# Output projection moved two segments behind in a hybrid decoder layer, with pass one of VectorE, ScalarE and GpSimd reordered around it

**Profiler page.** How to read it: one execution, slowest core, us unless ns; L and a number is a source line. 1 busy time by engine, 2 the same in 40 slices (tenths; PEclk the granted TensorE clock), 3 DMA queues, 4 the chain that set the end, 5 groups by cost and what they waited for, 6 DMA issues and landing times.

```text
span 791.5 us, 11495 instructions; the slowest of 8 cores (785.0 to 791.5 us)
## 1 busy us (share of the span) xinstructions
PE 726.0 (92%) x3690; PEld 361.5 (46%) x3690; DVE 507.3 (64%) x760; ACT 370.7 (47%) x617; POOL 301.6 (38%) x316
## 2 busy tenths in 40 slices
PE   1778796897889999999999999999999999999995
PEld 1335342443444455555555555555555444444442
DVE  2346959686878888878878888888877042222222
ACT  3369674866565555555555555555554021101111
POOL 6046437554556545345344334344346011000000
PEclk9999898999979999999999999999999999999998
DMA  9979259562997315550551341241235833332321
GB/s 197 144 213 196 73 143 223 102 159 67 180 208 195 111 49 80 80 81 2 79 81 15 41 54 19 36 54 22 32 54 88 195 132 134 107 107 106 107 81 53
DMA packets 77212, 81.14 MB, mean 103 GB/s; under 512 B 31712, under 2 KB 61792, under 8 KB 77152
## 3 DMA queue, kind: packets, MB, share of 16 engines
q1 hardware_dynamic: 41424, 55.99, 25.6%
q0 software_dynamic: 35728, 24.42, 22.9%
HBM read 78.66 MB, written 19.32 MB: 124 GB/s over the span
## 4 chain that ended last, share of the span: by engine, by line
PE 77%; DVE 6%; DMA 5%; issue 5%; ACT 3%; POOL 2%; DVEq 0%; POOLq 0%; ACTq 0%; SPq 0%
PE ps L884 33%; PE ps L940 22%; PE ps L878 10%; PE ps L862 7%; PE ps L813 4%; DMA sb_arena<-w_in 4%; DVE sb_arena L1249 3%; ACT sb_arena L961 3%; POOL sb_arena L625 1%; DVE sb_arena L1231 1%; DVE sb_arena L1197 1%; DMA sb_xa<-xp 1%; ACT L961 1%; DMA sb_vecs<-vecs 1%; POOL sb_H L595 1%
## 5 line engine op out<-in xcount | busy, mean ns | idle before, releaser
L1329 DVE SCALAR_TENSOR_TENSOR sb_arena<-ps,sb_vecs,sb_arena 128x832 f32<-128x832 f32 (+4 forms) x384 | 284.5, 772 | 63.8 <-ACT sb_arena L961 53.7
L884 PE MATMUL ps<-sb_H,sb_xa 128*128 128x418 bf16 (+1 forms) x1536 | 274.6, 339 | 0.3 <-issue 0.3
L961 ACT ACTIVATE sb_arena<-ps,sb_vecs 128x832 f32<-128x832 f32 (+6 forms) x184 | 162.4, 892 | 167.5 <-PE ps L884 136.3
L884 PEld LDWEIGHTS ps<-sb_H,sb_xa 128*128 128x128 bf16 x1536 | 150.2, 98 | 122.8 <-issue 0.7
L650 POOL TENSOR_TENSOR sb_arena<-sb_arena 128x832 bf16<-128x832 f32 (+1 forms) x72 | 125.1, 1738 | 192.0 <-ACT sb_arena L961 156.6
L961 ACT ACTIVATE sb_arena<-sb_arena 128x832 f32<-128x832 f32 (+5 forms) x126 | 102.8, 831 | 184.7 <-DVE sb_arena L1384 157.2
L813 PE MATMUL ps<-sb_H,sb_arena 128*128 128x448 bf16 (+4 forms) x480 | 100.1, 372 | 9.2 <-ACT sb_arena L961 6.0
L562 POOL TENSOR_SCALAR sb_stats<-sb_stats 128x1 f32<-128x1 f32 x51 | 15.8, 311 | 228.1 <-ACT sb_arena L961 226.7
L878 PE MATMUL ps<-sb_H,sb_xa 128*128 128x512 bf16 x384 | 86.6, 379 | 0.0
L1384 DVE TENSOR_TENSOR sb_arena<-ps,sb_arena 128x1024 f32<-128x1024 f32 x17 | 20.8, 1223 | 92.3 <-PE ps L940 92.3
L940 PE MATMUL ps<-sb_arena 128*128 128x512 bf16 x340 | 78.9, 379 | 0.0
(11 more groups left out here) (84 smaller groups left out, 527.2 us busy)
## 6 DMA issues: line engine op xcount, KB each, us to landing
sb_xa<-ffn_up POOLq DMA_DIRECT2D x24, 512.0 KB, 7.9
x1s<-sb_arena SPq DMA_DIRECT2D x17, 512.0 KB, 5.4
sb_arena<-x1s SPq DMA_DIRECT2D x17, 512.0 KB, 4.2
y<-sb_arena SPq DMA_DIRECT2D x17, 512.0 KB, 2.9
sb_xa<-xp SPq DMA_DIRECT2D x16, 512.0 KB, 7.5
sb_arena<-xp SPq DMA_DIRECT2D x16, 512.0 KB, 5.0
sb_arena<-ffn_down POOLq DMA_DIRECT2D x5, 512.0 KB, 11.1
sb_arena<-w_in POOLq DMA_DIRECT2D x2, 1024.0 KB, 26.5
```

Of the source, the lines that this page charges most:

```text
L884: ins = e.matmul(bk[:, SLOT_AT + n0 * i:SLOT_AT + n0 * i + UP_N[i]], lhsT=wt[:, kc, :], rhs=H[:, kc, c0 + n0 * i:c0 + n0 * i + UP_N[i]], s ...
L961: return e.activation(out=out, in_=in_, func=func, **kw)
L1329: e.scalar_tensor_tensor(out=o_, in0=i_, scalar=vcol(V_FCW, a * 48 + ch), in1=o_, op0=ALU.mult, op1=ALU.add).then_inc(s["v_ut"], 1)
```

**Old kernel.**

| what | value |
|---|---|
| time, median of 3 runs | 794.09 us (792.08 to 794.17) |
| the profiled execution's own time | 793.03 us |
| its span on the slowest core | 791.5 us |
| busy share of the span: TensorE, VectorE, ScalarE, GpSimd | 92%, 64%, 47%, 38% |
| start of zx on TensorE, segments 1, 2, 3, 4 | 68.91, 114.55, 159.59, 204.45 us |
| start of the up projection on TensorE | 241.95 us |
| TensorE busy from 250 to 290 us, and from 345 to 700 us | 39.31 of 40, 355.00 of 355 us |

**Task.**

```python
h = rmsnorm(x, norm1_g)
z = h @ w_in                                  # 1024 -> 1536: zx, zg, zp of 512 each
xc = causal_dwconv(zx, w=4)
r, i = sigmoid(xc @ wa + ba), sigmoid(xc @ wx + bx)      # per head
a = exp(-8 * r * softplus(-lam))
hl = scan(h[t] = a[t] * h[t-1] + sqrt(1 - a[t]**2) * (i * xc)[t])
mixed = concat(hl * gelu(zg), pool_mixer(zp))  # the pool: means over windows of 2, 4, 8, 16
x = x + mixed @ w_out
u = causal_dwconv(rmsnorm(x, norm2_g) @ ffn_up, w=3)     # 1024 -> 6144
x = x + (gelu(u_gate) * u_val) @ ffn_down
y = rmsnorm(x, final_g)                        # and the new states
```

**Modification.** The output projection runs two segments behind: segment k projects the tiles of k-2, its first tile between zp and the pool's products, the rest behind zg; the tiles of segment 3 follow the loop. The gate products move from GpSimd to VectorE, behind each chunk's scan, and the squares go: ScalarE makes the squared decay with a second Exp of twice the scale. The terms of the FFN state move to VectorE. The norms of pass one move ahead of the recurrence in VectorE's list, and ahead of the pool's partial sums in GpSimd's. In segment 0 zg comes after the gates, the next tiles are loaded before the third part of w_in, and the decay and root of segment 0 are done in segment 1. Tiles 6 and 7 of the first norm use the second norm's buffers.

```diff
 # PSUM banks: as TensorE's order below
 # TensorE
-        for c in P_ORD:                       # segment 0
-            w_in_mm(k, 4 + c)
-        w_in_mm(k, 8); w_in_mm(k, 9)
-        n1_turn(n1[0]); w_in_mm(k, 10); n1_turn(n1[1]); w_in_mm(k, 11)
...
                     for c in P_ORD:
                         w_in_mm(k, 4 + c)
+                    for j in o[:1]:
+                        w_out_mm(k - 2, j)
                     for c in P_ORD:
                         pool_mm(k, c)
                     gates_mm(k)
                     for i in range(8, 12):
                         w_in_mm(k, i)
-                    w_out_mm(k - 1, o[0])
-                    w_out_mm(k - 1, o[1])
-                    w_out_mm(k - 1, o[2])
-                    if len(o) == 4:
-                        w_out_mm(k - 1, o[3])
+                    for j in o[1:]:
+                        w_out_mm(k - 2, j)
+                for j in O_OF[NSEG - 2]:
+                    w_out_mm(NSEG - 2, j)
 # GpSimd
-                        half_sums(k, P_ORD[:3])
-                        for j in left[1:]:
-                            rstd2(j)
                         for j in n1[2:]:
                             rstd1(j)
-                        for c in range(4):
-                            mix(k - 1, c)
-                    squares(k)
+                        half_sums(k, P_ORD[:3])
+                        for j in left_of(k):
+                            rstd2(j)
+                        for j in now[:1]:
+                            rstd2(j)
 # ScalarE
+                        act(a2[c][:, 0:L], tr[c][:, 0:L], AF.Exp, scale=dcol(D_H2C, c), bias=dcol(D_H2C, c)).then_inc(s["a_exp"], 1)
                         act(tr[c][:, 0:L], tr[c][:, 0:L], AF.Exp, scale=dcol(D_HC, c), bias=dcol(D_HC, c)).then_inc(s["a_exp"], 1)
...
+                    if k == 1:
+                        decay(0)
+                        root(0)
+                    zp_out(k, P_ORD[0])
...
 # VectorE
+                    for c in c2:                  # end of recurrence
+                        q.wait_ge(s["pe_win"], 12 * (k + 1) + (4 if k + 1 < NSEG else 0))
+                        q.wait_ge(s["a_gz"], 4 * k + c + 1)
+                        e.tensor_tensor(out=H[:, c, col:col + L], in0=a2[c][:, 0:L], in1=gz[c][:, 0:L], op=ALU.mult).then_inc(s["v_mix"], 1)
...
-                        recurrence(k - 1, (0, 1))
-                        for j in left[1:]:
-                            n2_xn(j)
-                        recurrence(k - 1, (2, 3))
-                        f1(k)
                         for j in n1[2:]:
                             n1_xn(j)
-                        x1_add(o[0])
-                        x1_add(o[1])
-                        n2_xn(o[0])
+                        recurrence(k - 1, (0,))
+                        for j in o[:1]:
+                            x1_add(j)
+                        for c in range(1, 4):
+                            recurrence(k - 1, (c,))
+                        for j in left_of(k) + now[:1]:
+                            n2_xn(j)
+                        f1(k)
...
+                    for j in o[1:]:
+                        x1_add(j)
+                    for j in now[1:]:
+                        n2_xn(j)
```

More of the change, by code:

```diff
@@ L183, in ut, with o_of, now_of @@
         return UT0[up_no(pr, si)] + n
+    def o_of(k):
+        return O_OF[k - 2] if k >= 2 else ()
     def left_of(k):
-        return O_OF[k - 2][-2:] if k >= 2 else ()
+        return O_OF[k - 3][-1:] if k >= 3 else ()
+    def now_of(k):
+        return o_of(k) if k == NSEG - 1 else o_of(k)[:-1]
     bank_no, freed_by = {}, []
@@ L472, in _ @@
                 q.wait_ge(s["in_win1"], 16)
+                for j in N1_OF[1]:
+                    load_xa(j)
                 e.dma_start(out=stpool.rearrange("p a b c -> p (a b c)"), in_=stpool_d[:, :]).then_inc(s["in_stpool"], 16)
                 q.wait_ge(s["in_win2"], 16)
-                for j in N1_OF[1]:
-                    load_xa(j)
                 e.dma_start(out=sth.rearrange("p a b -> p (a b)"), in_=sth_d[:, :]).then_inc(s["in_sth"], 16)
@@ L480, in _, with to_h, to_h1 @@
                     load_xb(j)
[L481 to L491, removed]
-                        load_xb(j + 3)
[L493 to L497, removed]
+                def to_h(j):
+                    turn_n2(j)
+                    if j + 3 < NTILES:
+                        load_xb(j + 3)
+                def to_h1(j):
+                    turn_n1(j)
+                    if j + 4 < NTILES:
+                        load_xa(j + 4)
+                for k in range(NSEG):
+                    o = o_of(k)
+                    now = now_of(k)
+                    if k == 0:
+                        for j in N1_OF[1]:
+                            load_xa(j + 4)
+                    elif k + 1 < NSEG:
+                        for j in N1_OF[k + 1][2:]:
+                            to_h1(j)
+                    for j in left_of(k):
+                        to_h(j)
+                    for j in o[:1]:
+                        spill_x1(j)
+                    for j in now[:1]:
+                        to_h(j)
+                    if k + 2 < NSEG:
+                        for j in N1_OF[k + 2][:2]:
+                            to_h1(j)
+                    if k == NSEG - 2:
                         q.wait_ge(s["v_n1xn"], NTILES)
@@ L502, in _ @@
                         e.dma_start(out=hc.rearrange("p a b c -> p (a b c)"), in_=stffn_d[:, :]).then_inc(s["in_stffn"], 16)
-                    for j in o:
+                    for j in o[1:]:
                         spill_x1(j)
[L505 to L509, removed]
+                    for j in now[1:]:
+                        to_h(j)
+                for j in O_OF[NSEG - 2] + O_OF[NSEG - 1]:
+                    spill_x1(j)
+                    to_h(j)
                 q.wait_ge(s["p_olc"], 4)
@@ L651, in gate_mult @@
                                     op=ALU.mult).then_inc(s["p_gm"], 1)
-                def squares(k):
-                    L = seg_len(k)
-                    for c in range(4):
[L656 to L661, removed]
                 for k in range(NSEG):
                     n1 = N1_OF[k + 1] if k + 1 < NSEG else ()
-                    o = O_OF[k - 1] if k > 0 else ()
-                    left = left_of(k)
+                    o = o_of(k)
+                    now = now_of(k)
                     if k == NSEG - 1:
@@ L680, in _ @@
                     if k == 0:
-                        rstd1(n1[0])
-                        half_sums(k, P_ORD[:1])
-                        rstd1(n1[1])
+                        for j in n1:
+                            rstd1(j)
                         e.dma_start(out=w_out_bf, in_=w_out_v[:, :, :]).then_inc(s["in_wout"], 16)
-                        half_sums(k, P_ORD[1:3])
-                        rstd1(n1[2])
-                        rstd1(n1[3])
+                        half_sums(k, P_ORD[:3])
                         q.wait_ge(s["in_stpool"], 16)
@@ L694, in _ @@
                     else:
-                        half_sums(k, P_ORD[:3])
-                        for j in left[1:]:
-                            rstd2(j)
                         for j in n1[2:]:
                             rstd1(j)
-                        for c in range(4):
-                            mix(k - 1, c)
-                    squares(k)
-                    for j in (o[:-1] if k < NSEG - 1 else o):
+                        half_sums(k, P_ORD[:3])
+                        for j in left_of(k):
+                            rstd2(j)
+                        for j in now[:1]:
+                            rstd2(j)
+                    if k + 2 < NSEG:
+                        for j in N1_OF[k + 2][:2]:
+                            rstd1(j)
+                    for j in now[1:]:
                         rstd2(j)
-                    if k == 2:
+                    if k == 3:
                         q.wait_ge(s["h2T%d" % ((S_TILE - 1) % 2)], 16 * ((S_TILE + 1) // 2))
@@ L709, in _ @@
                         e.tensor_copy(out=H[:, :, C_REST - 2:C_REST], in_=H[:, :, P0 - 2:P0]).then_inc(s["p_gap"], 1)
[L710 to L715, removed]
+                o = O_OF[NSEG - 2]
+                rstd2(o[0])
+                rstd2(o[1])
+                rstd2(o[2])
                 o = O_OF[NSEG - 1]
@@ L898, in _ @@
                             w_in_mm(k, 4 + c)
-                        w_in_mm(k, 8)
-                        w_in_mm(k, 9)
                         n1_turn(n1[0])
-                        w_in_mm(k, 10)
                         n1_turn(n1[1])
-                        w_in_mm(k, 11)
                         gates_mm(k)
                         n1_turn(n1[2])
+                        w_in_mm(k, 8)
                         n1_turn(n1[3])
+                        for i in range(9, 12):
+                            w_in_mm(k, i)
                         for c in P_ORD:
@@ L917, in _ @@
```

(107 more changed lines are left out.)

84 lines of the change are left out of this document (32 added, 52 removed).

**Forecast.** VectorE was to set the pace from segment 1 on, its list waiting in places. The stretch of 173 us would lose 5 to 11 us, segment 0 one or two more, about 9 us: 785 us, range 773 to 797.

**After the run.** The edit cost 3.8% of the run time.

| what | before | after |
|---|---|---|
| median | 793.09 us | 820.72 us (819.88 to 830.63) |
| ratio, with its 95% interval | | 1.0378 [1.0296, 1.0460] |
| the profiled execution's own time, its span on the slowest core | 793.03, 791.5 us | 819.88, 818.3 us |
| start of zx on TensorE, segments 1, 3, 4 | 68.91, 159.59, 204.45 us | 66.14, 165.69, 206.28 us |
| start of the up projection | 241.95 us | 266.48 us |

The kernel is slower by 27.6 us. Nearly all of it lies ahead of the first tile of segment 4 (26.9 us); the order of TensorE's work from there on is as before.

A forecast was written before the change was run, and what follows sets the result against it.

The forecast's parts named there:

- The sum of the forecast: Segments 1 to 4 fall from 173 to 162 to 168 us, segment 0 gives one or two: about 9 us less.
- Segment 1 has no tile to project, while three tiles come behind the loop: Output projection: TensorE idles in segment 1 and does three tiles later, each 16 products at 0.39 us or less.
- Most of 18.2 us of waits go: TensorE, pass one: most of the waits for pool's products (8.4 and 3.7 us) and gate products (6.1 us) disappear.
- the losing side: Pass one: VectorE, waiting in order for ScalarE's norms, decay and root, idles as before; about 802 us, chance of slower 0.18.
- Waits ahead of the pool are covered by a tile: TensorE, pass one: a ready tile ahead of the pool's products fills their waits, 8.4 and 3.7 us in all.
- VectorE sets the pace: From segment 1 on VectorE, not TensorE, limits: 3.1 us more makes 39 us of a segment, about 151 us in four.
- idle share: VectorE, four segments, slower case: it idles as large a share as now, 151 / 0.8 = 189 us where 173 were.

**Why the prediction was wrong.**

The forecast was 785 us, 773 to 797. The time is 820.7 us, and slower was the less likely side. The step that failed is the stretch from segment 1 to the up projection: the forecast took it from 173 us to 162 to 168, and it took 200.3. Segment 0 did come out 2.8 us shorter (zx of segment 1 starts at 66.14 us instead of 68.91), a little more than the one or two that were forecast.

**The main cause.** The change has three reorderings that made pass one worse, each worth 8 to 10 us, and they nearly add: the second segment of lag in TensorE's list, decay and root of segment 0 ahead of segment 1's copies in ScalarE's, and the places of the norms in those of VectorE, ScalarE and GpSimd. With the projection put back to one segment behind the kernel took 811.3 us; with only decay and root of segment 0 put back, 811.7 us; with both, 803.6 us; with the order of the norms back as well, 793.9 us, 1.0021 [1.0004, 1.0038] of the kernel before. So 26.8 of the 27.6 us are order, and the rest of the change, the work that moved between engines among it, costs little (0.3 to 3.0 us by that interval). The sum of the forecast had too little for the lag and nothing for the other two.

**"Segment 1 has no tile to project, while three tiles come behind the loop": seen, and priced too low.** The prediction took 5 to 11 us off the four segments in spite of it. Against the kernel with the projection one segment behind, the changed kernel has four tiles less done when segment 4 begins, and is only 7.4 us earlier there (206.28 against 213.71 us). Four tiles are some 13.8 us of products (the six behind zg of segment 4 take 20.7 us). From there to the up projection it needs 19.6 us more (60.2 against 40.6): the four tiles, exposed now, and 4.2 us for a transposed tile, which the up projection waits for and which is projected one segment later. The difference, 12.2 us at the start of the up projection, is 9.4 us in the end. Work was taken from where TensorE was waiting anyway and put where it sets the end. In the kernel before, the second segment of lag alone cost less, some 6 us; there segment 4 came 17.8 us earlier, more than the four tiles, but the up projection waited 7.5 us for the transposed tile.

**"Most of 18.2 us of waits go": the 6.1 us for gate products went, those ahead of the pool's products came back larger.** The tile that was to fill them exists only from segment 2 on. In segment 1 ScalarE runs decay and root of segment 0 from 73.3 to 83.8 us, ahead of the copies of zp, and TensorE waits 12.3 us for the sums made from them. With these two calls back the products start 8.4 us sooner after zx, and the time fell by 9.1 us. The calls were in the diff; the sum had no term for them but the sentence on the losing side.

**"Waits ahead of the pool are covered by a tile": bought with other waits.** The tile itself waits 8.9 us for VectorE's taps, which free the banks that it takes. Its sum and norm stand in the middle of VectorE's and ScalarE's lists, and the gates wait 4.9 us for the sum and more for ScalarE. With all tiles behind zg, still two segments behind, the kernel took 818.4 us, no difference that the intervals show.

**"VectorE sets the pace", with 3.1 us more work in a segment: its work did not grow.** From 66 to 206 us VectorE is busy for 105.5 us in the kernel before and for 97.8 us in the one with the three orders put back, which has the gate products and nearly the same other work. (The changed kernel's 95.6 us there say nothing: four sums and five norms of tiles fall out of that stretch.) In the kernel before with the exchange of engines alone the 448-column gate products add 7.6 us, but with GpSimd's products gone the scans of that size fell from 1460 to 1188 ns and two other groups from 781 to 619 and from 1014 to 620 ns, 10.0 us together. That exchange shortened the stretch from segment 1 to the up projection by 5.5 us; that kernel still took 6.9 us longer, with TensorE waiting 6.7 us behind that stretch for VectorE's first taps, which explains a part of it. Busy shares did not show the limit: no engine was full. We read the traces as a ring (ScalarE's copies, VectorE's taps and recurrence, ScalarE's tanh, VectorE's product that frees the buffer for the next copies) in which each list is worked in order and which sets the pace of pass one; that rests on the waits and the code, and no run tested it by itself.

**The losing side was named, with a kind of cause that was right in part.** The sentence had VectorE waiting in order for ScalarE's norms, decay and root, with an idle share as before, at 802 us. Lists worked in order were the cause: decay and root 9.1 us, the order of the norms and the recurrence 9.7 us. VectorE did wait in order: in the changed kernel its taps wait 14.9 us for ScalarE's copies from 60 to 260 us, 0.3 us in the kernel before. But no wait of its recurrence for decay and root shows; what these held up was the copies of zp, and through GpSimd's sums TensorE. The idle share was put at one fifth; from 66 to 206 us it was 0.25 before and 0.32 after. The projection behind the loop, which was to hide part of the delay, cost time of its own.

**What stays open.** The norms and the recurrence were put back as one group; which call within it costs most was not tried. It was put back only on top of the other two, so its cost by itself is not known. The last 0.2% was not divided.

**What to carry to other kernels.**

Work that fills a wait must exist in every stage, the first one too, and what it leaves behind at the end must be priced at full where nothing hides it, with the wait of whatever needs the last piece (4.2 to 12.5 us here). Where several engines work their lists in order around a ring, ask of each call that moves ahead in one list what stands behind it: 10.5 us of ScalarE work ahead of a copy delayed TensorE by 8.4 us. Busy shares of 0.67 to 0.75 on TensorE, VectorE and ScalarE, as in the changed kernel from 66 to 206 us, do not say which one sets the pace; look at the waits. And compare busy times only over stretches that hold the same work.

**What the runs showed of the hardware.**

Taking the gate products and the squares off GpSimd, and nothing else, made VectorE's own instructions faster: the scan of 448 columns took 1460 ns before and 1188 ns in the run with the exchange alone. In that run two gate products took 3.47 us while GpSimd worked at the state terms, and 0.90 us while it did not. The Trainium skill, "SBUF — State Buffer", section "SBUF: two separate sides", says that VectorE and GpSimd share one pair of ports, and that an operation of VectorE with two inputs in SBUF and one of GpSimd that reads SBUF keep each other out of it; these two pairs of numbers agree.

The second Exp brought no table load with it: 16 loads of 1283 ns from 40 to 310 us, before and after. The Trainium skill, "ScalarE: Activation LUTs", section "Table sets: the hidden batching unit", advises to batch functions by their table set; the traces agree, as both Exps stand in one batch.

The granted clock was lower where TensorE waited more: 0.84 from 66 to 206 us in the changed kernel, 0.93 before, and 0.91 with the three orders put back. In the changed kernel it was 1.00 (2.4 GHz) from 66.20 to 78.40 us, then TensorE stood still for 12.3 us, and from 90.75 to 97.30 us it was 0.50 (1.2 GHz): two of the pool's products took 0.91 us there and 0.54 us in segment 2.
